# Samples' banded attention on TensorE: queries and probabilities stand still in four column strips, cached keys and values move, and cached keys are loaded with d first

## The chip, the cores and the metric

The kernel runs on one core of a Trainium2 chip. The metric is the device time of one execution in microseconds (us); TensorE's granted clock has two levels here, 2.4 GHz (shown as 1.00) and 1.2 GHz (0.50).

## The reference

One inference step of a two-layer decoder trunk, on 256 prompt tokens and on 8 samples with 4 new tokens each (288 token columns in all). In each layer a sliding-window attention group (8 query heads, 2 key/value heads of width 128, window 128) stands beside 4 retention heads; then an output projection and a SwiGLU block. The part that the change touches is the attention of the samples' 32 new tokens over 128 cached positions and over their own new positions:

```python
k_all = jnp.concatenate([cache_k_win[l].astype(k_s.dtype), k_s], axis=1)
v_all = jnp.concatenate([cache_v_win[l].astype(v_s.dtype), v_s], axis=1)
o_swa = _swa_attend(q_s[:, None], k_all[:, None], v_all[:, None], qpos_s, kpos_s, sinks[l], rel_bias)
...
s = jnp.einsum('bnqkgd,bnjkd->bnkgqj', qg, k).astype(jnp.float32) * (hd ** -0.5)
s = jnp.where(valid[None, :, None, None], s + bias[None], -1e30)
m = jnp.maximum(jnp.max(s, axis=-1, keepdims=True), sink)
p = jnp.exp(s - m)
p = p / (jnp.sum(p, axis=-1, keepdims=True) + jnp.exp(sink - m))
o = jnp.einsum('bnkgqj,bnjkd->bnqkgd', p.astype(v.dtype), v)
```

## The kernel before

Every large product (input projection, output projection, SwiGLU) is cut into *rounds*. A round is 256 output columns of a weight matrix by up to 2048 rows; it arrives as four loads `raw[0..3]`, issued by SyncE, and is worked off in eight slices j0 to j7. For each slice ScalarE writes `w_hi` (the weights rounded to fp32r), VectorE writes `w_lo` (what the rounding left), and TensorE makes twelve products of 288 columns (`products`, L976, L978, L980: hi x hi, hi weights x lo tokens, lo weights x hi tokens). A slice of `w_hi`/`w_lo` lives in one of four buffers, so the other engines run at most four slices ahead of TensorE.

Inside a layer there is a loop over four groups `g` (so eight groups in all). A group has four rounds r to r+3 (a retention head's q, k, v and gate), and between their slices, in an order written out by hand on each engine, stands everything else: the attention of two prompt heads (`scores(h)`, `transpose_probs(h)`, `values(h)`), the attention of two samples (batch entries 2g and 2g+1) with all 8 heads, and the retention of head g. `split(r, a, b)` on ScalarE and VectorE is their part of the slices a to b-1, `in_pair(r, ..., a, b)` is TensorE's. Work is handed over by semaphores, small results through PSUM banks 4 to 7, whose uses are listed in `BANK_USES`; `fill` waits until the bank's last reader is through, `filled` until it has been written, `copied` until it has been read.

The samples' attention in a group, before:

- GpSimd loads `kc` and `vc` (cached keys and values of two samples, positions on the partitions) with `load_group`.
- TensorE transposes `kc` behind `scores(0)` (L1090, bank use "kcT"), ScalarE copies the result to `kcT` (d on the partitions).
- Behind slice j0 of round r+1 TensorE makes the scores transposed, with the keys as standing weights and 16 query columns moving (L1103, "sampT"); ScalarE copies them to `samp_sT`.
- Behind `transpose_probs(0)` TensorE transposes them back (L1111) and adds the samples' own new keys (L1113): "samp_s", 64 rows of 160 columns. VectorE scales, adds biases, takes the maximum; ScalarE takes the exponential; VectorE normalises `samp_p`.
- TensorE transposes `samp_p` (L1128, L1129, "samp_pT"), ScalarE copies it out, and TensorE multiplies with the values as standing weights and 16 or 32 columns of probabilities moving (L1136, L1141, "samp_pv"). ScalarE and VectorE read that bank into `cat_hi` and `cat_lo`.
- Behind it, after slice j5 of round r+2, stands "state_q" (L1154): sixteen matmuls with 32-column weights `q_own` whose outputs lie in the four strips of 32 partitions, 256 columns of the retention state moving.

```python
                    for kv in range(KV):
                        nc.tensor.matmul(bank("samp_pv", 32, P, 32 * kv), v_tok_s[:, P * kv:P * kv + P],
                                         samp_pnT[:, 32 * kv:32 * kv + 32], start=(kv == 0), stop=False,
                                         skip_group_check=True)
                        for b in range(2):
                            c0 = 32 * kv + 16 * b
                            ins = nc.tensor.matmul(bank("samp_pv", 16, P, c0), vc[:, b, P * kv:P * kv + P],
                                                   samp_pT[:, c0:c0 + 16], start=False, stop=True,
                                                   skip_group_check=True)
                    is_filled(ins, "samp_pv")
                    in_pair(r + 2, 0, pair + 1, 5, 6)
                    pe.wait_ge(qr_ready, done + 1)
                    pe.wait_ge(state_loaded, done * 32 + 32)
                    fill("state_q")
```

At the start of the program GpSimd writes the bias table to memory (`bias_rows`), reads it back for the samples with 32 small loads (`bias_s`), waits for them, and then issues the copies of the two caches into the outputs (`new_ks`, `new_vs`, memory to memory).

## Time and profile before

| | |
|---|---|
| median of three runs | 2715.16 us (2713.46 to 2715.79) |
| the profiled execution's own time | 2715.43 us |
| its span, first to last instruction | 2713.9 us |
| TensorE matmuls busy | 2632.7 us, 97% of the span |
| VectorE busy | 1503.6 us, 55% |
| ScalarE busy | 1248.3 us, 46% |
| mean granted clock of TensorE | 0.992 |

Matmuls are pipelined, so the recorded durations overlap; what a block costs is read from the start of one row to the start of a later one. An fp32 matmul is recorded as two passes (x2), a transpose as one. In the timelines PE is TensorE's matmuls, PEld its weight loads, DVE VectorE, ACT ScalarE, POOL GpSimd.

### The profile page before, as it was taken

What the parts mean: (1) busy time and instruction counts of PE and PEld (TensorE: products, weight loads), DVE (VectorE), ACT (ScalarE), POOL (GpSimd) and SP (SyncE); (2) the same over time, 40 slices, a digit from 0 to 9 for tenths busy, and PEclk for the clock granted to TensorE, in tenths of its full rate; (3) what the DMA queues carried; (4) which work ended last, traced back from release to release, by engine and by line L of the source; (5) the groups of instructions that cost most, each with busy time, mean ns of one, the idle gap of its engine ahead of it and who ended that gap; (6) DMA issues with size and microseconds to landing.
All of it is one profiled execution on the core that took longest, in us unless ns stands there. A gap on an engine that the chain in (4) does not pass through costs nothing.

```text
span 2713.9 us, 53788 instructions
## 1 busy us (share of the span) xinstructions
PE 2632.7 (97%) x19722; PEld 2598.8 (96%) x19722; DVE 1503.6 (55%) x2387; ACT 1248.3 (46%) x2237; POOL 175.1 (6%) x219
## 2 busy tenths in 40 slices
PE   5899999999999999999999999999999999999997
PEld 4899999999999999999999999999999999999996
DVE  5456666655555555445455666666555555544545
ACT  3355555544444444444444555544444444444443
POOL 3400001100000000000010000010000000000000
PEclk9899999999999999999999999999999999999998
DMA  6845556555555555554556556555555555555554
GB/s 160 259 133 193 195 184 190 155 170 162 168 164 161 168 166 159 160 157 156 162 158 191 194 192 197 159 168 161 168 165 160 168 166 158 169 162 155 156 161 136
DMA packets 425971, 458.96 MB, mean 169 GB/s; under 512 B 16317, under 2 KB 414989, under 8 KB 425840
## 3 DMA queue, kind: packets, MB, share of 16 engines
q1 hardware_dynamic: 407488, 404.38, 48.4%
q0 software_dynamic: 14432, 48.36, 5.6%
q10 hardware_dynamic: 3984, 5.34, 0.6%
q8 instruction: 41, 0.67, 0.1%
q14 instruction: 26, 0.21, 0.0%
HBM read 434.54 MB, written 27.53 MB: 170 GB/s over the span
## 4 chain that ended last, share of the span: by engine, by line
PE 62%; issue 31%; DMA 2%; DVE 2%; DVEq 1%; ACT 1%; POOLq 1%; ACTq 0%; SPq 0%
PE ps L976 19%; PE ps L978 19%; PE ps L980 19%; DMA raw<-w_in 2%; DVE w_lo L646 1%; PE ps L1217 1%; PE ps L1226 1%; PE ps L1154 1%; DVE xg_lo L658 0%; PE ps L1175 0%; PE ps L993 0%; PE ps L1141 0%; PE ps L1205 0%; DVEq L906 0%; ACT w_hi L360 0%
## 5 line engine op out<-in xcount | busy, mean ns | idle before, releaser
L646 DVE TENSOR_TENSOR w_lo<-raw,w_hi 128x512 fp32r<-128x512 f32 x1572 | 1077.5, 695 | 924.7 <-ACT w_hi L360 908.6
L360 ACT ACTIVATE w_hi<-raw 128x512 fp32r<-128x512 f32 x1572 | 959.9, 620 | 1127.6 <-PE ps L980 1089.4
L976 PE MATMUL ps<-xg_hi,w_hi 128*128 128x288 f32 x4224 | 1267.4, 300 | 39.6 <-DVE w_lo L646 35.4
L980 PE MATMUL ps<-xg_hi,w_lo 128*128 128x288 f32 x4224 | 1248.8, 296 | 0.0
L978 PE MATMUL ps<-xg_lo,w_hi 128*128 128x288 f32 x4224 | 1248.3, 296 | 0.0
L976 PEld LDWEIGHTS ps<-xg_hi,w_hi 128*128 128x128 f32 x4224 | 797.7, 189 | 46.4 <-DVE w_lo L646 34.3
L978 PEld LDWEIGHTS ps<-xg_lo,w_hi 128*128 128x128 f32 x4224 | 797.0, 189 | 0.5
L980 PEld LDWEIGHTS ps<-xg_hi,w_lo 128*128 128x128 f32 x4224 | 797.1, 189 | 0.0
L976 PE MATMUL ps<-cat_hi,w_hi 128*128 128x288 f32 x1024 | 303.6, 296 | 15.4 <-DVE w_lo L646 15.4
L980 PE MATMUL ps<-cat_hi,w_lo 128*128 128x288 f32 x1024 | 303.2, 296 | 0.0
L978 PE MATMUL ps<-cat_lo,w_hi 128*128 128x288 f32 x1024 | 303.0, 296 | 0.0
L980 PE MATMUL ps<-hid_hi,w_lo 128*128 128x288 f32 x896 | 265.0, 296 | 0.0
L978 PE MATMUL ps<-hid_lo,w_hi 128*128 128x288 f32 x896 | 264.9, 296 | 0.0
L976 PE MATMUL ps<-hid_hi,w_hi 128*128 128x288 f32 x896 | 264.7, 295 | 0.0
L976 PEld LDWEIGHTS ps<-cat_hi,w_hi 128*128 128x128 f32 x1024 | 192.4, 188 | 18.4 <-issue 18.3
L978 PEld LDWEIGHTS ps<-cat_lo,w_hi 128*128 128x128 f32 x1024 | 192.8, 188 | 0.1
L980 PEld LDWEIGHTS ps<-cat_hi,w_lo 128*128 128x128 f32 x1024 | 192.2, 188 | 0.0
L978 PEld LDWEIGHTS ps<-hid_lo,w_hi 128*128 128x128 f32 x896 | 168.5, 188 | 0.0
L976 PEld LDWEIGHTS ps<-hid_hi,w_hi 128*128 128x128 f32 x896 | 168.3, 188 | 0.0
L980 PEld LDWEIGHTS ps<-hid_hi,w_lo 128*128 128x128 f32 x896 | 168.2, 188 | 0.0
L1300 POOL TENSOR_TENSOR sq_acc<-sq_acc,pair_tmp 128x288 f32<-128x288 f32 x32 | 27.2, 849 | 1813.0 <-ACT pair_tmp L380 1813.0
L658 DVE SCALAR_TENSOR_TENSOR xg_lo<-x_res,gains,xg_hi (+1 forms) x80 | 63.3, 835 | 62.4 <-ACT xg_hi L372 62.4
(200 smaller groups left out, 1242.4 us busy)
## 6 DMA issues: line engine op xcount, KB each, us to landing
raw<-w_gate_up SPq DMA_DIRECT2D x352, 512.0 KB, 3.6
raw<-w_in SPq DMA_DIRECT2D x178, 512.0 KB, 3.6
raw<-w_down SPq DMA_DIRECT2D x160, 512.0 KB, 3.7
raw<-w_o SPq DMA_DIRECT2D x64, 512.0 KB, 4.2
st<-state POOLq DMA_DIRECT2D x16, 1024.0 KB, 7.7
new_rs<-st POOLq DMA_DIRECT2D x16, 1024.0 KB, 5.9
raw<-w_down SPq DMA_DIRECT2D x32, 256.0 KB, 2.9
yT<-x_res ACTq DMA_DIRECT2D x4, 576.0 KB, 3.1
```

What stands on the lines that cost most here:

```text
L360: nc.scalar.activation(w_hi[q][:, 0:n, :], raw[s][:, n * (j % 2):n * (j % 2) + n, :], ACT.Copy).then_inc(hi_ready[q], 1)
L646: nc.vector.tensor_tensor(w_lo[q][:, 0:n, :], raw[s][:, n * (j % 2):n * (j % 2) + n, :], w_hi[q][:, 0:n, :].bitcast(F32), ALU.subtract).th ...
L658: ins = nc.vector.scalar_tensor_tensor(xg_lo[:, bass.ds(t + c, 1), :], x_res[:, bass.ds(t + c, 1), :], gains[:, norm, bass.ds(t + c, 1)], ...
L976: nc.tensor.matmul(out, w_hi[q][:, t, cols], x_hi[:, x, :], start=(k == 0), stop=False, skip_group_check=True)
L978: nc.tensor.matmul(out, w_hi[q][:, t, cols], x_lo[:, x, :], start=False, stop=False, skip_group_check=True)
L980: ins = nc.tensor.matmul(out, w_lo[q][:, t, cols], x_hi[:, x, :], start=False, stop=(k == kts - 1), skip_group_check=True)
L1154: ins = nc.tensor.matmul(bank("state_q", PAIR, NS, 0, NS * j), q_own[:, d, NS * b:NS * b + NS], st[:, 2 * b + d, :], start=(h + d == 0), s ...
L1217: ins = nc.tensor.matmul(bank("ret_st", PAIR, P, PAIR * d), kr_tok[:, b, P * d:P * d + P], vr_tok[:, b, :], start=(b == 0), stop=(b == 1))
L1226: ins = nc.tensor.matmul(bank(f"st{b}", PAIR, P, PAIR * d), k_own[:, b % OWN, P * d:P * d + P], v_stack[:], start=True, stop=True)
L1300: nc.gpsimd.tensor_tensor(sq_acc[:], sq_acc[:], pair_tmp[:, 0, :], ALU.add)
```

## The change

The attention of the two samples is turned round. Queries and probabilities become the standing weights, 32 columns wide, in four strips (a strip is 32 rows of the output: key/value head by sample, half of its rows meant for the other sample and not used), and keys and values move, 128 columns at a time.

- The cached keys come from memory with d first (a second input `cache_kT`, laid out before the launch), so `kc`, its four transposes and ScalarE's copy go.
- The transposed scores ("sampT"), their copy and the transpose back go. "samp_s" is 4 matmuls over the cached keys and 4 over the own keys, into 128 rows; the own mask now has the bias in it.
- "samp_pT" transposes 128 rows; "samp_pv" is 4 matmuls with `samp_pnT` (32 rows) and 4 with `samp_pT`, all into strips, with the tokens on the partitions.
- So a copy `samp_o` by ScalarE and a transpose "samp_oT" by TensorE are new; `cat_hi` and `cat_lo` are made from samp_oT.
- At the start 16 bias loads replace 32, and one addition on GpSimd follows them.

```diff
-                    pe.wait_ge(group_loaded, done * 48 + 48)
-                    fill("kcT")
-                    for b in range(2):
-                        for kv in range(KV):
-                            ins = nc.tensor.transpose(bank("kcT", P, P, PAIR * b + P * kv),
-                                                      kc[:, b, P * kv:P * kv + P], ident)
-                    is_filled(ins, "kcT")
                     in_pair(r, 0, pair, 6, 7)
                     scores(1)
                     in_pair(r, 0, pair, 7, 8)
-                    in_pair(r + 1, 1, pair, 0, 1)
-                    copied(pe, "kcT", layer, g)
-                    fill("sampT")
-                    for kv in range(KV):
-                        for b in range(2):
-                            c0 = 32 * kv + 16 * b
-                            ins = nc.tensor.matmul(bank("sampT", 16, P, c0), kcT[:, 2 * b + kv, :],
-                                                   samp_q[:, c0:c0 + 16], start=True, stop=True)
-                    is_filled(ins, "sampT")
-                    in_pair(r + 1, 1, pair, 1, 4)
+                    in_pair(r + 1, 1, pair, 0, 4)
                     transpose_probs(0)
-                    copied(pe, "sampT", layer, g)
+                    pe.wait_ge(group_loaded, done * 48 + 48)
                     fill("samp_s")
-                    steady(pe)
-                    nc.tensor.transpose(bank("samp_s", P, 64), samp_sT[:], ident)
-                    for kv in range(KV):
-                        ins = nc.tensor.matmul(bank("samp_s", NS, 32, P, 32 * kv), samp_q[:, 32 * kv:32 * kv + 32],
+                    for strip in range(4):
+                        kv, b = strip // 2, strip % 2
+                        nc.tensor.matmul(bank("samp_s", P, 32, 0, 32 * strip), samp_q[:, 32 * kv:32 * kv + 32],
+                                         kcT[:, 2 * b + kv, :], start=True, stop=True)
+                    for strip in range(4):
+                        kv = strip // 2
+                        ins = nc.tensor.matmul(bank("samp_s", NS, 32, P, 32 * strip), samp_q[:, 32 * kv:32 * kv + 32],
                                                kT[:, kv, NP:T], start=True, stop=True)
...
-                    nc.tensor.transpose(bank("samp_pT", 64), samp_p[:, 0:P], ident[0:64, 0:64])
-                    is_filled(nc.tensor.transpose(bank("samp_pT", 64, NS, 64), samp_p[:, P:P + NS],
-                                                  ident[0:64, 0:64]), "samp_pT")
+                    nc.tensor.transpose(bank("samp_pT", P), samp_p[:, 0:P], ident)
+                    is_filled(nc.tensor.transpose(bank("samp_pT", P, NS, P), samp_p[:, P:P + NS], ident), "samp_pT")
...
+                    for strip in range(4):
+                        nc.tensor.matmul(bank("samp_pv", P, 32, 0, 32 * strip), samp_pnT[:, 32 * strip:32 * strip + 32],
+                                         v_tok_s[:, P * (strip // 2):P * (strip // 2) + P], start=True, stop=False)
+                    for strip in range(4):
+                        kv, b = strip // 2, strip % 2
+                        ins = nc.tensor.matmul(bank("samp_pv", P, 32, 0, 32 * strip),
+                                               samp_pT[:, 32 * strip:32 * strip + 32], vc[:, b, P * kv:P * kv + P],
+                                               start=False, stop=True)
                     is_filled(ins, "samp_pv")
                     in_pair(r + 2, 0, pair + 1, 5, 6)

+                    copied(pe, "samp_pv", layer, g)
+                    fill("samp_oT")
+                    is_filled(nc.tensor.transpose(bank("samp_oT", P), samp_o[:], ident), "samp_oT")
...
-            for b in range(2):
-                for h in range(HEADS):
-                    row = (h // 4) * 32 + b * 16 + (h % 4) * DT
-                    pool.dma_start(bias_s[row:row + DT, 0:P],
-                                   shifted(h, 0, [[XLEN - 1, DT], [1, P]])).then_inc(bias_s_loaded, 16)
...
+            for strip in range(4):
+                for b in range(2):
+                    rows = slice(32 * strip + 16 * b, 32 * strip + 16 * b + 16)
+                    heads = 4 * (strip // 2)
+                    pool.dma_start(bias_s[rows, 0:P], shifted(heads, 0, [[P * XLEN, 4], [XLEN - 1, DT], [1, P]])
+                                   ).then_inc(bias_s_loaded, 16)
...
-                    for dst, src in ((kc, cache_k), (vc, cache_v)):
-                        pool.dma_start(dst[:], src[bass.ds(layer, 1), bass.ds(g * 2, 2)].rearrange(
-                            "l b w k d -> w (l b) (k d)")).then_inc(group_loaded, 16)
+                    pool.dma_start(kcT[:], cache_kT[bass.ds(layer, 1), bass.ds(g, 1)].rearrange(
+                        "l g d b k w -> d (l g b k) w")).then_inc(group_loaded, 16)
```

TensorE's order from scores(0) to the scores of the samples, before (ps is PSUM; L976 to L980 are the products; ISA rows wait for a semaphore; x4 means four such instructions):

```order
L1063 MATMUL ps<-kT,q_head 128x256
L1086 ISA
L296 ISA
L1090 MATMUL ps<-cst,kc 128x128 x4
L976 MATMUL ps<-xg_hi,w_hi 128x288
...
L1103 MATMUL ps<-samp_q,kcT 128x16 x4
...
L1070 MATMUL ps<-cst,probs_79 128x128 x3
L300 REGISTER_ALU
L296 ISA
L1111 MATMUL ps<-cst,samp_sT 64x128
L1113 MATMUL ps<-kT,samp_q 32x32 x2
```

The same stretch of the changed kernel (its lines are numbered anew: L977 to L981 are the products, L1064 the end of scores):

```order
L1064 MATMUL ps<-kT,q_head 128x256
L977 MATMUL ps<-xg_hi,w_hi 128x288
...
L1071 MATMUL ps<-cst,probs_78 128x128 x3
L1093 ISA
L301 ISA
L1097 MATMUL ps<-kcT,samp_q 32x128 x4
L1101 MATMUL ps<-kT,samp_q 32x32 x4
```

The transposes of kc and the matmuls on kcT no longer stand among the products; the scores over cached keys stand in samp_s, and the wait for the group's loads (L1093) moved there.

TensorE's order from samp_pv to the retention's state_q, before:

```order
L1136 MATMUL ps<-samp_pnT,v_tok_s 128x32
L1141 MATMUL ps<-samp_pT,vc 128x16 x2
L1136 MATMUL ps<-samp_pnT,v_tok_s 128x32
L1141 MATMUL ps<-samp_pT,vc 128x16 x2
...
L980 MATMUL ps<-xg_hi,w_lo 128x288
L1148 ISA
L296 ISA
L1154 MATMUL ps<-st,q_own 32x256 x16
```

And in the changed kernel (samp_o is ScalarE's copy of samp_pv):

```order
L1124 MATMUL ps<-v_tok_s,samp_pnT 32x128 x4
L1128 MATMUL ps<-vc,samp_pT 32x128 x4
...
L981 MATMUL ps<-xg_hi,w_lo 128x288
L305 REGISTER_ALU
L301 ISA
L1136 MATMUL ps<-cst,samp_o 128x128
L1138 ISA
L301 ISA
L1144 MATMUL ps<-st,q_own 32x256 x16
```

Six matmuls became eight in strips, and a wait for ScalarE (L305, L301) and a transpose stand ahead of state_q.

## Rows read from the trace of the kernel before

**Rows 1.** Page, busy us, share of the span, instructions of each engine.

```profile
PE 2632.7 (97%) x19722; PEld 2598.8 (96%) x19722; DVE 1503.6 (55%) x2387; ACT 1248.3 (46%) x2237; POOL 175.1 (6%) x219
```

**Rows 2.** Timeline, TensorE, first group: start us, us, engine, line, op, shape.

```profile
140.65 0.60 PE L1063 MATMUL ps<-kT,q_head 128*128 128x256 f32 x2
141.08 0.60 PE L1090 MATMUL ps<-cst,kc 128*128 128x128 f32 x4
141.44 0.38 PE L976 MATMUL ps<-xg_hi,w_hi 128*128 128x288 f32 x1
...
143.33 0.60 PE L1063 MATMUL ps<-kT,q_head 128*128 128x256 f32 x2
144.00 0.40 PE L976 MATMUL ps<-xg_hi,w_hi 128*128 128x288 f32 x1
```

**Rows 3.** Timeline, VectorE, same stretch; in brackets idle before, and its releaser.

```profile
141.64 0.15 DVE L720 COPY stats<-sink_p 128x1 f32 x1 [3.17 <-PE ps L1063]
...
143.26 1.29 DVE L646 TENSOR_TENSOR w_lo<-raw,w_hi 128x512 fp32r<-128x512 f32 x2
```

**Rows 4.** Timeline, TensorE, transposed scores of the samples, first group.

```profile
147.29 0.96 PE L1103 MATMUL ps<-samp_q,kcT 128*128 128x16 f32 x8
...
148.31 0.30 PE L978 MATMUL ps<-xg_lo,w_hi 128*128 128x288 f32 x1
```

**Rows 5.** Timelines of VectorE and TensorE, slice j3 of round r+1, second group.

```profile
220.87 0.68 DVE L646 TENSOR_TENSOR w_lo<-raw,w_hi 128x512 fp32r<-128x512 f32 x1
...
222.40 0.29 PE L976 MATMUL ps<-xg_hi,w_hi 128*128 128x288 f32 x1
```

**Rows 6.** Timeline, TensorE, samp_s, first group.

```profile
153.29 0.27 PE L1111 MATMUL ps<-cst,samp_sT 128*64 128x128 f32 x1
153.49 0.26 PE L1113 MATMUL ps<-kT,samp_q 128*32 128x32 f32 x4
153.68 0.40 PE L976 MATMUL ps<-xg_hi,w_hi 128*128 128x288 f32 x1
```

**Rows 7.** Timeline, TensorE, around samp_pT, first group.

```profile
166.47 0.29 PE L980 MATMUL ps<-xg_hi,w_lo 128*128 128x288 f32 x1
...
166.95 0.40 PE L976 MATMUL ps<-xg_hi,w_hi 128*128 128x288 f32 x1
```

**Rows 8.** Timeline, TensorE, around samp_pv, first group.

```profile
170.10 0.29 PE L980 MATMUL ps<-xg_hi,w_lo 128*128 128x288 f32 x1
170.33 0.40 PE L1136 MATMUL ps<-samp_pnT,v_tok_s 32*128 32x32 f32 x2
170.66 0.62 PE L1141 MATMUL ps<-samp_pT,vc 128*128 128x16 f32 x4
...
172.01 0.38 PE L976 MATMUL ps<-xg_hi,w_hi 128*128 128x288 f32 x1
```

**Rows 9.** Chain that ended last, state_q of two groups: start, us, what.

```profile
173.85 1.86 PE ps L1154 x32
...
244.88 1.86 PE ps L1154 x32
```

**Rows 10.** Timelines of ScalarE and VectorE, reading samp_pv, first group.

```profile
172.34 0.29 ACT L519 ACTIVATE cat_hi<-ps 128x32 f32 x2 [1.28 <-PE ps L1141]
...
172.84 0.33 DVE L823 TENSOR_TENSOR cat_lo<-ps,cat_hi 128x32 f32 x2 [2.58 <-ACT cat_hi L519]
```

**Rows 11.** Timeline, GpSimd, first bias load and first cache copy.

```profile
72.10 0.52 POOL L1344 DMA_DIRECT2D bias_s<-bias_rows  x1 [32.61 <-DMA bias_rows<-setup_rows]
...
92.19 0.53 POOL L1351 DMA_DIRECT2D new_ks<-cache_k  x1 [1.71 <-DMA bias_s<-bias_rows]
```

**Rows 12.** Chain that ended last, first weight load behind the cache copies.

```profile
93.62 17.03 DMA raw<-w_in
```

**Rows 13.** Stretches: window, length, busy us (x instructions) per engine, granted clock, DMA share, GB/s.

```profile
107.90:112.10 4.20, 0.05 (x2) 0.02 (x1) 0.76 (x2) 1.42 (x3) 0.00 (x0) 0.92 1.12 320
112.10:118.20 6.10, 6.10 (x25) 6.10 (x26) 2.43 (x4) 1.48 (x3) 3.98 (x5) 0.50 0.91 252
```

More of the change, by code:

```diff
@@ L81 @@
     "pre": (("rms_mix", 4), ("k_tok", 7), ("v_tok", 5), ("v_tok_s", 7)),
-    "group": (("s0", 4), ("kcT", 5), ("s1", 4), ("sampT", 6), ("pT0", 5), ("samp_s", 6), ("pT1", 5),
-              ("pv0", 6), ("pv1", 7), ("samp_pT", 5), ("samp_pv", 4), ("state_q", 6), ("o0", 6), ("o1", 7), ("kr_tok", 5),
+    "group": (("s0", 4), ("s1", 4), ("pT0", 5), ("samp_s", 6), ("pT1", 5),
+              ("pv0", 6), ("pv1", 7), ("samp_pT", 5), ("samp_pv", 4), ("samp_oT", 7), ("state_q", 6), ("o0", 6), ("o1", 7), ("kr_tok", 5),
               ("kr_copies", 4), ("ret_s", 5), ("vr_tok", 4), ("vr_copies", 5), ("ret_st", 4),
@@ L161, in hybrid_trunk @@
         biasT = over("biasT", [P, 2, NP])
-        kc = over("kc", [P, 2, PAIR])
+        kcT = over("kcT", [P, 4, P])
         vc = over("vc", [P, 2, PAIR])
-        samp_sT = over("samp_sT", [P, 64])
         state_o = nc.alloc_sbuf_tensor_at("state_o", [P, PAIR], F32, offset=at[0])
-        samp_p = over("samp_p", [64, P + NS])
-        samp_pT = over("samp_pT", [P, 64])
-        samp_pnT = over("samp_pnT", [NS, 64])
+        samp_o = nc.alloc_sbuf_tensor_at("samp_o", [P, P], F32, offset=at[0])
+        samp_p = over("samp_p", [P, P + NS])
+        samp_pT = over("samp_pT", [P, P])
+        samp_pnT = over("samp_pnT", [NS, P])
         samp_q = over("samp_q", [P, 64])
@@ L189, in hybrid_trunk @@
         q_head = over("q_head", [P, 2, NP])
-        kcT = over("kcT", [P, 4, P])
+        at[0] += (OWN * PAIR - 2 * NP) * 4
         q_own = nc.alloc_sbuf_tensor_at("q_own", [P, 2, DB * (NS + DT)], F32, offset=at[0])
@@ L209, in table, with samp_heads @@
             return cst[0:parts, a:b]
+        def samp_heads(kv):
+            rows = bank("samp_oT", 64, P, 64 * kv).rearrange("p (x n) -> p x n", n=16)
+            return rows[:, 0:4:3, :].rearrange("p b (h t) -> p b h t", h=4)
         ident, ones, eps, cos, sin = (table(n) for n in ("ident", "ones", "eps", "cos", "sin"))
@@ L457, in _ @@
                     split(r + 1, 0, 1)
-                    filled(act, "kcT", layer, g)
-                    copy_out(kcT[:], "kcT", 512)
                     def exponentials(h):
@@ L483, in _ @@
                     exponentials(1)
-                    filled(act, "sampT", layer, g)
-                    copy_out(samp_sT[:], "sampT", 64)
                     split(r + 1, 4, 6)
@@ L511, in _ @@
                     filled(act, "samp_pT", layer, g)
-                    copy_out(samp_pT[:], "samp_pT", 64, done=False)
-                    copy_out(samp_pnT[:], "samp_pT", 64, NS, 64)
+                    copy_out(samp_pT[:], "samp_pT", P, done=False)
+                    copy_out(samp_pnT[:], "samp_pT", P, NS, P)
                     split(r + 2, 7, 8)
@@ L516, in _ @@
                     filled(act, "samp_pv", layer, g)
+                    copy_out(samp_o[:], "samp_pv", P)
+                    filled(act, "samp_oT", layer, g)
                     steady(act)
@@ L823, in _ @@
                         ins = nc.vector.tensor_tensor(
-                            where[0], bank("samp_pv", 32, P, 32 * h).rearrange("p (b h t) -> p b h t", b=2, h=4),
-                            where[1].bitcast(F32), ALU.subtract)
-                    ins.then_inc(bank_read[BANK_OF["samp_pv"]], 1)
+                            where[0], samp_heads(h), where[1].bitcast(F32), ALU.subtract)
+                    ins.then_inc(bank_read[BANK_OF["samp_oT"]], 1)
                     dve.sem_inc(group_used, 1)
@@ L1134, in _ @@
                     fill("samp_pv")
-                    for kv in range(KV):
-                        nc.tensor.matmul(bank("samp_pv", 32, P, 32 * kv), v_tok_s[:, P * kv:P * kv + P],
-                                         samp_pnT[:, 32 * kv:32 * kv + 32], start=(kv == 0), stop=False,
-                                         skip_group_check=True)
-                        for b in range(2):
-                            c0 = 32 * kv + 16 * b
-                            ins = nc.tensor.matmul(bank("samp_pv", 16, P, c0), vc[:, b, P * kv:P * kv + P],
-                                                   samp_pT[:, c0:c0 + 16], start=False, stop=True,
-                                                   skip_group_check=True)
+                    steady(pe)
+                    for strip in range(4):
[6 more added lines that the diff above has]
+                                               start=False, stop=True)
                     is_filled(ins, "samp_pv")
                     in_pair(r + 2, 0, pair + 1, 5, 6)
+                    copied(pe, "samp_pv", layer, g)
+                    fill("samp_oT")
+                    is_filled(nc.tensor.transpose(bank("samp_oT", P), samp_o[:], ident), "samp_oT")
                     pe.wait_ge(qr_ready, done + 1)
@@ L1242, in _ @@
                     sum_partitions("gnorm", layer, [rot_tmp[:, v, :] for v in range(2)], g)
-                copied(pe, "samp_pv", layer, RH - 1)
+                copied(pe, "samp_oT", layer, RH - 1)
                 pe.wait_ge(cat_ready, layer * RH + RH - 1)
```

64 lines of the change are left out of this document (35 added, 29 removed).

## The prediction

> **What bounds the kernel now.** I read the page first: TensorE is busy 97% of the span [rows 1]. So a change pays only by what it takes out of TensorE's queue, and only where no other engine stands behind the saving. Then the timeline of TensorE in the first group of layer 0 (the groups recur every 71 us, 173.85 to 244.88 in [rows 9], eight in all) gives what each block of the samples' attention costs as start to start, because recorded durations overlap. Its large products set the scale: twelve of them and the 0.22 of a 128-column score matmul fit between 141.44 and 143.33, so one takes 0.13 us [rows 2]. A lone 256-column fp32 matmul takes 0.43 (140.65 to 141.08), in two passes of 0.215; a 128-column pass is half of that, 0.107.
>
> Last I looked for places where TensorE waits inside a group. There is one: the slice after scores(1) should start at 143.33 + 0.43 = 143.76 and starts at 144.00 [rows 2]. What it waits for is VectorE, which began at 141.64, when scores(0) was complete, ran the head's softmax steps and reached the w_lo of that slice at 143.26 [rows 3]. That chain starts when scores(0) ends and contains nothing of the samples.
>
> **The change part by part**, per group, on TensorE.
>
> 1. *Four transposes of kc go* (0.36: 141.08 to 141.44, [rows 2]). They stand behind scores(0), ahead of the slice that waits at 144.00. VectorE's chain is released by scores(0), so the slice still starts at 144.00 and the wait grows from 0.24 to 0.60. I count nothing. If the chain were not the limit it would be worth at most 8 x 0.36 = 2.9 us; that end stays in the range.
>
> 2. *The four transposed-score matmuls go* (8 passes of 16 columns). From their start at 147.29 to the second product behind them at 148.31 is 1.02, of which one product's 0.13 stays: 0.89 goes [rows 4]; the first product behind a block of short matmuls is itself spaced wider, and that goes too. What is late next: w_lo of slice j3 of the same round. In the second group it ends at 220.87 + 0.68 = 221.55 and TensorE starts that slice at 222.40, a lead of 0.85 [rows 5]. TensorE comes 0.89 earlier and needs 0.05 from the end of a w_lo to its start (as at 144.00), so it waits 0.09. VectorE's steps up to there hang on scores(0) and scores(1), as in point 1, so they do not move. Gain 0.80.
>
> 3. *samp_s*: before, one transpose and two matmuls, 153.29 to 153.68, 0.39 [rows 6]. After: 8 passes of 128 columns and 8 of 32 over four strips. The trace has the same form: L1154 (32 passes of 256 columns, 32-column weights, four strips) takes 1.86 [rows 9], 0.058 a pass against 0.215 alone, so four run side by side. Entering strips costs 0.10 (153.29 + 0.107 to 153.49) and leaving about 0.10. A round of 32-column passes is about 0.045 (the two rounds of L1113 and the exit fill 153.49 to 153.68). So 0.10 + 0.11 + 0.11 + two of 0.045 + 0.10 = 0.51: +0.12.
>
> 4. *samp_pT*: 166.47 + 0.13 to 166.95 is 0.35 [rows 7]. After, a full 128-column transpose (0.107), the entry (0.10), a second (0.107), the exit (0.10): 0.41, +0.06.
>
> 5. *samp_pv*: 170.10 + 0.13 to 172.01 is 1.78 [rows 8]; narrow outputs, but every pass pays for loading a 128-column weight. After: entry 0.09, two rounds of 128 columns with 32-row weights (0.12 each, a little for the staggered starts), the change from 32 to 128 rows (170.33 to 170.66, less two passes that take 0.16 together: about 0.17), two rounds of 0.12, exit 0.10: 0.84. Gain 0.93.
>
> 6. *samp_oT*: one more transpose, +0.11. It waits for ScalarE's copy of samp_pv. ScalarE stood idle 1.28 before it read samp_pv [rows 10]; the block is 0.93 shorter, so it is still ready 0.3 ahead. Its copy (about 0.3) with two hand-overs of 0.2 ends 0.7 behind the block, and TensorE has twelve products, 1.6, in front of the transpose: covered with 0.9 to spare. Without that cover 0.7 would show, 5.6 us over eight groups. Queued behind ScalarE's new wait is the copy of state_q, which waits for TensorE's later matmuls anyway. VectorE already stood 2.58 for cat_hi [rows 10]; cat_hi now comes about one slice later relative to samp_pv, but the w_lo behind it is needed only after state_q, the retention keys and two slices.
>
> Sum: -0.80 + 0.12 + 0.06 - 0.93 + 0.11 = -1.44 a group, 8 x 1.44 = 11.5 us.
>
> Costed at nothing: the copies of kcT and samp_sT that ScalarE loses, and VectorE's operations on 128 instead of 64 partitions (same columns, one fewer operation and drain before the exponential). Both are off TensorE's path; if they gave TensorE anything it would be through the 0.24 wait, which they do not feed. The load of kcT replaces that of kc, same bytes, issued by GpSimd behind the group before, as now.
>
> *Start of the program.* GpSimd issues 32 small bias loads from 72.10, then the copies of the two caches at 92.19 [rows 11]. With 16 loads, these copies start up to 10 us earlier. They are not free: SyncE's load of a weight chunk issued at 93.62 takes 17.03 to land behind them [rows 12], TensorE then idles 4.2 (107.90 to 112.10) and its granted clock stands at 0.50, the 1.2 GHz level, for the 6.1 us that follow, where 25 products take 6.10 instead of 3.3, 2.8 us more [rows 13]. Moved, the collision remains. The first chunk caught is issued between 0 and one chunk's period (24 products, 3.2 us) behind the copies; here it was 1.4. So the idle time becomes 4.2 + 1.4 minus that lag: 2.4 to 5.6. The clock may stay up (-2.8) or be low for as long again (+2.8). Taken at nothing, with bounds of about -4.6 and +4.2.
>
> The profiled execution took 2715.43, 0.27 above the median of the runs. 2715.43 - 11.5 = 2703.9; for the median **2703.6 us**.
>
> **The rivals.**
>
> *The strips take turns.* Then each of the 24 passes of 128 columns a group costs 0.107. samp_s: 0.10 + 0.86 + 0.24 + 0.10 = 1.30 (+0.91); samp_pv: 0.09 + 1.71 + 0.17 + 0.10 = 2.07 (+0.29). With the other terms: -0.80 + 0.91 + 0.06 + 0.29 + 0.11 = +0.57, 8 x 0.57 = 4.6 us slower, 2719.7 for the median. It decides from 0.027 + 1.44/24 = 0.087 a pass upward. Against it: 0.058 for passes twice as long [rows 9]. Chance 0.05.
>
> *Weight loads show between the short passes.* These passes last half as long as L1154's, so they hide half as much loading. A group has 8 rounds of four passes; if each showed a load as an entry does, at most 0.10 [rows 6], the gain falls by 0.8 a group: 5.1 us left, 2710.3. Against it: L1154's 0.058 is only 0.004 above a quarter of 0.215 [rows 9]. Chance 0.07. The Trainium skill ("TensorE: Matmul & The Clock Gate", Part 3) says that a weight load overlaps running matmuls only if it goes to other row groups; all four strips use the same rows, so by it 32 loads a group of about 27 ns each (its columns over 1.2) would show, an estimate of 6.8 us less gain and 2710.7. The L1154 row disagrees: no room for 27 ns in 0.004.
>
> *A wait takes the place.* If w_lo of j3 came as late as before relative to TensorE's new start, up to all of step 2 would be lost (0.80 x 8 = 6.4, 2710.3); half of it, 2707.1. For it: that lead is only 0.85. Against it: VectorE's order is unchanged and nothing is added before it. Likewise for ScalarE at samp_oT. Chance 0.09.
>
> *The start moves.* As above, 2699.3 to 2708.1 with the gain intact. Chance 0.15 for more than 2 us either way.
>
> *As forecast*, 2701 to 2706.5: 0.64.
>
> **How the numbers follow.** Within 0.2%, 5.4 us, a measurement can't tell this kernel from no change; so faster means under 2709.7. The forecast, the start and half of the loads and most of the waits lie there: 0.64 + 0.15 + 0.03 + 0.05 = 0.87. Slower (over 2720.6) only if strips take turns and the start goes badly: 0.03. Same: 0.10. The range takes in the start's lower bound nearly whole and the waits above: 2698.5 to 2710.
>
> **What would show it.** In the changed profile: the group's period 71.04 down to about 69.6; L1154's neighbours, samp_s near 0.5 and samp_pv near 0.85 start to start, with four passes starting within 0.03; the wait before the slice after scores(1) grown to 0.6, so that the transposes' 0.36 is not to be found; no idle time at samp_oT; the copies of the caches some 5 to 10 us earlier with a stall of 2.4 to 5.6 behind them. The prediction is wrong if passes of different strips start 0.1 apart, if TensorE idles more than 0.2 at j3, or if the samples' transposes turn out to take two passes in a strip.

## The result, and the profile after

The changed kernel takes **2696.18 us** (median of four runs, 2695.52 to 2699.87); the kernel before, run beside it, 2715.47 (2713.46 to 2716.37). The ratio is 0.9936, with a 95% interval of 0.9922 to 0.9951: 19.3 us faster. The forecast was 2703.6 with a range of 2698.5 to 2710: the direction was right, the gain is 7.8 us larger than forecast, and the time lies below the range.

The page of the changed kernel answers [rows 1]: busy time, share, instructions of each engine.

```profile
PE 2617.7 (97%) x19754; PEld 2577.8 (96%) x19754; DVE 1501.4 (56%) x2387; ACT 1244.2 (46%) x2229; POOL 165.7 (6%) x204
```

TensorE's timeline of the first group: start us, us, engine, line, operation, shape, in brackets idle time before and its releaser. These rows answer [rows 2, 6, 7, 8].

```profile
140.21 0.38 PE L1063 MATMUL ps<-kT,q_head 128*128 128x128 f32 x2
...
142.67 0.60 PE L1064 MATMUL ps<-kT,q_head 128*128 128x256 f32 x2
143.77 0.40 PE L977 MATMUL ps<-xg_hi,w_hi 128*128 128x288 f32 x1 [0.51 <-DVE w_lo L648]
...
152.27 0.43 PE L1097 MATMUL ps<-kcT,samp_q 128*32 128x128 f32 x8
152.51 0.24 PE L1101 MATMUL ps<-kT,samp_q 128*32 128x32 f32 x8
152.68 0.40 PE L977 MATMUL ps<-xg_hi,w_hi 128*128 128x288 f32 x1
...
165.45 0.30 PE L981 MATMUL ps<-xg_hi,w_lo 128*128 128x288 f32 x1
165.58 0.27 PE L1116 MATMUL ps<-cst,samp_p 128*128 128x128 f32 x1
165.69 0.27 PE L1117 MATMUL ps<-cst,samp_p 128*32 128x128 f32 x1
165.72 0.38 PE L977 MATMUL ps<-xg_hi,w_hi 128*128 128x288 f32 x1
165.94 0.30 PE L979 MATMUL ps<-xg_lo,w_hi 128*128 128x288 f32 x1
...
169.08 0.42 PE L1124 MATMUL ps<-v_tok_s,samp_pnT 32*32 32x128 f32 x8
169.43 0.43 PE L1128 MATMUL ps<-vc,samp_pT 128*32 128x128 f32 x8
169.79 0.40 PE L977 MATMUL ps<-xg_hi,w_hi 128*128 128x288 f32 x1
...
171.48 0.27 PE L1136 MATMUL ps<-cst,samp_o 128*128 128x128 f32 x1
```

The reader is to see eight passes of 128 columns (L1097) inside 0.24 us, and eight (L1128) inside 0.36 with their exit; a wait of 0.51 in front of 143.77; and the transpose at 171.48 without any wait. The chain that ended last gives the group's period, 240.94 - 171.75 = 69.19 against 71.03 in [rows 9]:

```profile
171.75 1.86 PE ps L1144 x32
...
240.94 1.86 PE ps L1144 x32
```

To see where the rest came from, I took the start of the same slice in both timelines, over the whole program (us; a stretch runs to the start of the next one. SwiGLU and down projection start with the second of their rounds here, so their first round counts with the stretch ahead; the last stretch ends at the start of the last slice):

| stretch | before | change, layer 0 | change, layer 1 |
|---|---|---|---|
| start, to the first group | 130.87 | -0.22 | |
| the four groups | 283.9 | -7.39 | -7.38 |
| output projection | 115.4 | **+3.39** | **+3.38** |
| SwiGLU | 562.5 | -0.09 | -0.10 |
| down projection | 282.0, 277.4 | **-5.70** | **-5.79** |
| second layer's start; the end | | -0.11 | +0.60 |

The sum is -19.4, the difference of the spans (2713.9 and 2694.5). The groups give 14.8 of it, not 11.5; and 4.7 come from two projections that the change does not touch. Two things happen there. One is a wait. VectorE's `w_lo` after a residual add, and GpSimd's second addition in `add_squares` (squares of the new residual, L1302 before and L1292 after), start within 0.1 us of each other, and which comes first has changed places. Timelines of before, output projection and then down projection:

```profile
462.10 0.68 DVE L646 TENSOR_TENSOR w_lo<-raw,w_hi 128x512 fp32r<-128x512 f32 x1
462.09 1.35 POOL L1302 TENSOR_TENSOR sq_acc<-sq_acc,pair_tmp 128x288 f32<-128x288 f32 x1 [0.23 <-issue]
...
1192.66 0.83 POOL L1302 TENSOR_TENSOR sq_acc<-sq_acc,pair_tmp 128x288 f32<-128x288 f32 x1
1192.75 1.28 DVE L646 TENSOR_TENSOR w_lo<-raw,w_hi 128x512 fp32r<-128x512 f32 x1
1194.17 0.37 PE L976 MATMUL ps<-cat_hi,w_hi 128*128 128x288 f32 x1 [1.15 <-DVE w_lo L646]
```

The same places after:

```profile
455.14 0.83 POOL L1292 TENSOR_TENSOR sq_acc<-sq_acc,pair_tmp 128x288 f32<-128x288 f32 x1
455.23 1.29 DVE L648 TENSOR_TENSOR w_lo<-raw,w_hi 128x512 fp32r<-128x512 f32 x1
456.57 0.40 PE L977 MATMUL ps<-cat_hi,w_hi 128*128 128x288 f32 x1 [0.32 <-DVE w_lo L648]
...
1186.68 0.68 DVE L648 TENSOR_TENSOR w_lo<-raw,w_hi 128x512 fp32r<-128x512 f32 x1
1186.67 1.34 POOL L1292 TENSOR_TENSOR sq_acc<-sq_acc,pair_tmp 128x288 f32<-128x288 f32 x1 [0.23 <-issue]
1187.50 0.37 PE L977 MATMUL ps<-cat_hi,w_hi 128*128 128x288 f32 x1 [0.56 <-DVE w_lo L648]
```

When the addition goes out 0.14 after the first one it is 0.09 ahead of `w_lo`, and `w_lo` takes 1.28 instead of 0.68, for which TensorE waits. When it goes out 0.23 after, the two start together, `w_lo` takes its 0.68 and the addition pays (1.35 instead of 0.83). The Trainium skill ("SBUF — State Buffer", section "Who interferes with whom") says that a VectorE instruction with two SBUF inputs contends with a GpSimd instruction that reads SBUF, and that the order of issue decides which of them is blocked. The rows agree: whichever is second loses, `w_lo` 0.60 and the addition 0.52.

The other is the pace. Slices that wait for nothing took 1.600 us in both projections before, and 1.587 (output) and 1.590 on average (down) after; in the SwiGLU part 1.593 in both kernels.

### The profile page after: what moved, and what is told of

Its sections match the earlier page's. It is cut to its first block, busy times and chain, and to the rows that moved or that the text cites. A ratio compares the mean times of both kernels' runs of the same rounds, so it can differ in the third digit from the quotient of the medians.

```text
span 2694.5 us, 53805 instructions
## 1 busy us (share of the span) xinstructions
PE 2617.7 (97%) x19754; PEld 2577.8 (96%) x19754; DVE 1501.4 (56%) x2387; ACT 1244.2 (46%) x2229; POOL 165.7 (6%) x204
## 4 chain that ended last, share of the span: by engine, by line
PE 59%; issue 32%; DVE 3%; DMA 2%; DVEq 2%; ACT 1%; POOLq 1%; ACTq 0%; SPq 0%
PE ps L977 18%; PE ps L979 18%; PE ps L981 18%; DMA raw<-w_in 2%; DVE w_lo L648 1%; DVEq L907 1%; DVE xg_lo L660 1%; ACT w_hi L365 1%; ACT xg_hi L377 1%; PE ps L1207 1%; PE ps L1216 1%; PE ps L1144 1%; POOLq L1293 0%; PE ps L1165 0%; PE ps L994 0%
## 5 line engine op out<-in xcount | busy, mean ns | idle before, releaser
L977 PE MATMUL ps<-xg_hi,w_hi 128*128 128x288 f32 x4224 | 1268.4, 300 | 38.9 <-DVE w_lo L648 35.1
L981 PE MATMUL ps<-xg_hi,w_lo 128*128 128x288 f32 x4224 | 1250.2, 296 | 0.0
L977 PEld LDWEIGHTS ps<-xg_hi,w_hi 128*128 128x128 f32 x4224 | 798.5, 189 | 49.8 <-DVE w_lo L648 35.9
L981 PEld LDWEIGHTS ps<-xg_hi,w_lo 128*128 128x128 f32 x4224 | 797.9, 189 | 0.0
L977 PE MATMUL ps<-cat_hi,w_hi 128*128 128x288 f32 x1024 | 303.7, 297 | 11.1 <-DVE w_lo L648 11.1
L981 PE MATMUL ps<-cat_hi,w_lo 128*128 128x288 f32 x1024 | 301.6, 295 | 0.0
L977 PE MATMUL ps<-hid_hi,w_hi 128*128 128x288 f32 x896 | 263.8, 294 | 0.0
L981 PE MATMUL ps<-hid_hi,w_lo 128*128 128x288 f32 x896 | 263.7, 294 | 0.0
L977 PEld LDWEIGHTS ps<-cat_hi,w_hi 128*128 128x128 f32 x1024 | 192.5, 188 | 17.4 <-issue 10.3
L981 PEld LDWEIGHTS ps<-cat_hi,w_lo 128*128 128x128 f32 x1024 | 192.4, 188 | 0.0
L981 PEld LDWEIGHTS ps<-hid_hi,w_lo 128*128 128x128 f32 x896 | 168.4, 188 | 0.0
L977 PEld LDWEIGHTS ps<-hid_hi,w_hi 128*128 128x128 f32 x896 | 168.4, 188 | 0.0
```

The costliest lines, as they stand in the source:

```text
L977: nc.tensor.matmul(out, w_hi[q][:, t, cols], x_hi[:, x, :], start=(k == 0), stop=False, skip_group_check=True)
L981: ins = nc.tensor.matmul(out, w_lo[q][:, t, cols], x_hi[:, x, :], start=False, stop=(k == kts - 1), skip_group_check=True)
```

## The experiments

**Empty instructions in GpSimd's program.** The change makes GpSimd's program shorter. This run gives it the old length again.

```diff
+            for _ in range(12):
+                steady(pool)
             with pool.Fori(0, DEPTH) as layer:
```

> The changed kernel with 12 empty semaphore increments more in GpSimd's program, ahead of its layer loop; that program is then as long as before the change up to its loops over add_squares. Theory A (placement: where those loops lie in GpSimd's program decides whether the second add of a pair goes out 0.14 or 0.23 us behind the first, and so whether it stands ahead of or behind VectorE's urgent w_lo): the gaps swap back, short (0.14) in the down projection and long (0.23 or more) in the output projection. Then the output projection gets back 3.4 us a layer and the down projection loses 5.8 a layer: 2696.2 - 6.8 + 11.5 = about 2700.9. The groups stay as in the changed kernel. Rival B (the moved tiles or the earlier timing of the groups set it): nothing moves, 2696.2.

Measured: 2697.13 us (ratio 0.9936, 0.9920 to 0.9953). The gaps swapped exactly as expected, 0.14 in all down projection pairs and 0.23 or more in all output projection pairs, and the waits with them. TensorE's list of waits (us in total, times, longest) has no `w_lo` in this run's first output projection, and in its first down projection:

```profile
PE ps L977 <- DVE w_lo L648: 7.9, 7, 1.2
```

The changed kernel has in the same two:

```profile
PE ps L977 <- DVE w_lo L648: 2.1, 8, 0.3
...
PE ps L977 <- DVE w_lo L648: 3.7, 7, 0.6
```

The list shows less than the slices lose (2.1 of some 4.0 in the output projection): a product is recorded at 0.30 and the next one starts 0.13 behind it, so each wait is recorded about 0.17 short, and the first product behind it is spaced wider. So twelve instructions that do nothing decide which engine loses. But the time did not rise by 4.7 as I had written. Against the changed kernel the output projections gained 4.0 and 4.2, the down projections lost 4.4 and 4.1: the swap is worth nearly nothing on balance, and beside it some 4.5 us remain that these waits do not explain (the projections of this run are 0.6 to 1.7 shorter than before's, with the same waits). That is the pace.

**Four or twenty empty instructions in the kernel before.**

> The kernel before with 4 empty semaphore increments in GpSimd's program ahead of its layer loop, and nothing else. Theory A with a period of 16 instructions (12 fewer are 4 more): the gaps between the two adds swap as they did in the changed kernel, short in the output projection (TensorE loses about 4.2 a layer there to 0.47 and 0.1 a round), long in the down projection (about 4.3 a layer gained); in all about 2715 but for the start. Theory A with a longer period: gaps as before the change. Either way no attention term moves.

> The kernel before with 20 empty semaphore increments in GpSimd's program ahead of its layer loop, instead of the 4 that made both gaps short. Theory A with a period of 32 instructions (20 more are 12 fewer): the gaps of the changed kernel, short in the output projection and long in the down projection. Otherwise another pair. The waits of TensorE follow the gaps: about 4.1 us a layer where the gap of the output projection is short, 4.2 where that of the down projection is.

Measured: 2722.27 and 2724.68 (single profiled runs). Neither period holds: both gaps are short (0.14) in both runs. The output projection loses 3.86 a layer each time, the down projection changes by at most 0.05, no other stretch by more than 1.2 but the start. What in GpSimd's instruction stream costs the 0.09 us is left open; that its length decides is shown.

**Two small operations between the two additions**, so that the second one is always late.

```diff
+        spare = sb("spare", [P, 8])
         cat_hi = sb("cat_hi", [P, KT, T], F32R)
...
                 pool.drain()
+                for _ in range(2):
+                    nc.gpsimd.memset(spare[:], 0.0)
+                    pool.drain()
                 nc.gpsimd.tensor_tensor(sq_acc[:], sq_acc[:], pair_tmp[:, 1, :], ALU.add)
```

> The changed kernel with two memsets of a spare tile of 8 columns, each with its drain, between the first and the second add of add_squares, in both loops (they compute nothing that is used). Theory A (the second add collides with VectorE's first w_lo when it goes out ahead of it): the second add now starts behind that w_lo in both loops, the w_lo takes 0.68 instead of 1.28, and TensorE's wait of about 0.44 in each of the 16 output projection rounds goes; the down projection stays good. 2696.2 - 6.8 = about 2689.4. Rival B (TensorE waits there for something else, a transfer or ScalarE): 2696 as now. If the extra operations delay the hand-over of pair_tmp to ScalarE so far that it counts, slower than 2696.

> The kernel before with the same two memsets and drains between the two adds, and nothing else. Theory A: the down projection loses its 0.57 a residual add and what hangs on it, 11.5 us in all, the output projection stays: 2715.5 - 11.5 = about 2704.0. So more than a third of what the whole change gained could be had without touching the attention. Rival B: 2715.5.

Measured: in the changed kernel 2685.79 (ratio 0.9900, 0.9883 to 0.9916), in the kernel before 2702.95 (0.9957, 0.9941 to 0.9974). In the changed kernel the output projections fall by 4.0 us each, and no `w_lo` is waited for there; the down projections stay within 0.15. The profiled execution (2684.10) beat the expected 2689.4 by 5.3; of these 3.9 are the program's start, which varies between executions, and 1.2 the output projections, expected at 6.8 and measured at 8.0. In the kernel before, the down projections fall by 6.1 and 5.8. TensorE's waits in its first down projection, before and with the memsets:

```profile
PE ps L976 <- DVE w_lo L646: 7.7, 7, 1.2
...
PE ps L977 <- DVE w_lo L647: 3.7, 7, 0.6
```

The collision is shown; it is a bystander's cost that the kernel had before as well. But this edit does two things: `spare` also moves `cat_hi` and what lies behind it by 32 bytes. A run below moves the tiles alone and gets 1.9 and 1.6 in the down projections, so the collision's share is 4.2 in each, 8.4 in all. That the time came near the expected 2704.0 is partly luck: 11.5 had been expected of the collision alone.

**The four transposes behind scores(0), put back.**

```diff
                     scores(0)
+                    pe.wait_ge(group_loaded, done * 48 + 48)
+                    fill("s1")
+                    for b in range(4):
+                        nc.tensor.transpose(bank("s1", P), kcT[:, b, :], ident)
```

> The changed kernel with four transposes of kcT put back behind scores(0), where the kernel before had its four of kc (nothing reads what they write). Theory A (the slice behind scores(1) waits for VectorE's chain, which scores(0) releases, so the four were hidden): from scores(0) to that slice nothing changes, the wait in front of it shrinks by up to 0.36, and the profiled time stays within 0.5 us of 2696.0. Rival C (the removed transposes are part of the gain that the sum over the groups missed): 0.36 a group, 2.9 us more.

Measured: 2705.14, and slice j7 1.0 later a group. Both theories missed, because the edit was bad: `s1` shares its bank with `s0`, so the transposes waited for VectorE to read scores(0), which the old ones never did:

```profile
141.26 0.66 PE L1090 MATMUL ps<-cst,kcT 128*128 128x128 f32 x4 [1.13 <-DVE probs L725]
```

The next run uses the bank of `pT0` (`fill("pT0")`), as the old transposes did.

> The changed kernel with four transposes of kcT put back behind scores(0) (nothing reads what they write), now in the PSUM bank that the old ones used (the one of pT0), so that they wait only for what the old ones waited for. Theory A (the slices j6 and j7 behind scores(0) and scores(1) wait for VectorE's chain, so the four were hidden): the start of j7 behind scores(0) stays as it is, 0 a group, profiled time within 0.5 us of 2696.0 but for the program's start. Rival C: 0.36 a group, 2.9 us more over the eight groups.

```profile
139.67 0.60 PE L1064 MATMUL ps<-kT,q_head 128*128 128x256 f32 x2
140.11 0.60 PE L1090 MATMUL ps<-cst,kcT 128*128 128x128 f32 x4
140.46 0.38 PE L977 MATMUL ps<-xg_hi,w_hi 128*128 128x288 f32 x1
...
143.02 0.40 PE L977 MATMUL ps<-xg_hi,w_hi 128*128 128x288 f32 x1
```

Measured: 2696.91. From scores(0)'s second matmul to slice j7 it is 143.02 - 139.67 = 3.35, as in the kernel before (140.65 to 144.00, [rows 2]), and 3.34 in the changed kernel (0.22 behind 140.21, to 143.77). The groups differ by 0.04 a layer. The four transposes were free, as theory A says.

**64-row transposes added to samp_pT.**

```diff
+                    nc.tensor.transpose(bank("samp_pT", 64), samp_p[0:64, 0:P], ident[0:64, 0:64])
+                    nc.tensor.transpose(bank("samp_pT", 64, NS, P), samp_p[0:64, P:P + NS], ident[0:64, 0:64])
                     nc.tensor.transpose(bank("samp_pT", P), samp_p[:, 0:P], ident)
```

> The changed kernel with the two 64-row transposes of the kernel before put ahead of the two 128-row ones in samp_pT (on the first 64 rows; what they write is written again by the full ones). Theory D (a pass over 64 rows among passes over 128 costs an entry and an exit of about 0.1 each, so samp_pT became cheap because its rows became 128): the two cost 0.11 + 0.03 of passes plus about 0.2 to 0.25 for the changes of rows, +0.35 to 0.4 a group, about 3 us. Rival E (samp_pT became cheap for another reason, such as the wait for the probabilities): two transposes cost what the 128-row ones cost, 0.22 at most, 1.8 us.

```profile
162.94 0.29 PE L981 MATMUL ps<-xg_hi,w_lo 128*128 128x288 f32 x1
163.16 0.27 PE L1116 MATMUL ps<-cst,samp_p 64*128 64x64 f32 x1
163.27 0.22 PE L1117 MATMUL ps<-cst,samp_p 64*32 64x64 f32 x1
163.41 0.33 PE L1118 MATMUL ps<-cst,samp_p 128*128 128x128 f32 x1
163.58 0.27 PE L1119 MATMUL ps<-cst,samp_p 128*32 128x128 f32 x1
163.61 0.38 PE L977 MATMUL ps<-xg_hi,w_hi 128*128 128x288 f32 x1
```

Measured: slice j3 is 0.40 later a group, 3.2 us over the eight (profiled time 2696.71, with a start 2.5 shorter). The first 64-row pass starts 0.22 behind a product where a 128-row transpose starts 0.13 behind (165.45 to 165.58): theory D. The Trainium skill ("TensorEngine Tiling (Array Packing)", section "Key Properties") says that changing the tiling mode drains TensorE; the 64-row passes agree. The 128-row pass with 32 weight columns in the same rows shows no such cost (163.58 to 163.61).

**Eight more passes, all in one strip.**

```diff
+                    for b in range(4):
+                        nc.tensor.matmul(bank("samp_s", P, 32), samp_q[:, 0:32], kcT[:, b, :], start=True, stop=True)
                     for strip in range(4):
```

> The changed kernel with four more matmuls (eight passes of 128 columns) at the head of samp_s, all into column strip 0, whose output the regular ones write again. If passes of one strip follow each other at 0.107: +0.86 a group at samp_s, 6.9 us in all, against the 0.24 that eight such passes take when they are spread over four strips. If strips give nothing (passes take turns anyhow, and samp_s is short for another reason), +0.24 as for the regular ones.

The first and the last of the eight (L1096), first group:

```profile
153.90 0.95 PE L1096 MATMUL ps<-kcT,samp_q 128*32 128x128 f32 x7
...
154.69 0.27 PE L1096 MATMUL ps<-kcT,samp_q 128*32 128x128 f32 x1
```

Measured: +0.85 a group (2705.16), read at the slice behind. Eight passes that take turns in one strip cost 0.85; eight over four strips take 0.24 (152.27 to 152.51). The strips give a factor of 3.5.

**Whose is the pace?** Three kernels profiled once more, unchanged.

> The kernel before, unchanged, profiled once more. In the output and the down projection its slices that wait for nothing took 1.600 us, those of the changed kernel 1.587. Theory F (the pace belongs to a program): 1.600 again. Rival G (the pace falls out differently in every execution): another value between 1.587 and 1.600, and 0.6 to 0.9 us a layer less in the output projection, about 1.5 less in the down projection.

> The changed kernel, unchanged, profiled once more. Theory F: slices that wait for nothing at 1.587 in the output projection, 1.591 in the down projection, as in its first profile. Rival G: another pace, up to 1.600, and then up to 0.9 and 1.5 us a layer more.

> The kernel before with the two memsets between the adds, profiled once more. TensorE's program is that of the kernel before, yet its slices took 1.587 and 1.589. Theory F: the same again, so GpSimd's program sets TensorE's pace. Rival G: may be 1.600.

Measured: 2715.2, 2693.95 and 2702.14. Each projection came out within 0.2 us of its first profile, the kernel before within 0.01, at 1.600 again. So the pace belongs to a program (theory F), but the kernel before with the memsets, whose TensorE program is unchanged, kept 1.587 too. What it shares with the changed kernel is that `cat_hi`, `cat_lo`, `hid_hi` and `hid_lo`, which TensorE moves in these two projections and nowhere else, lie elsewhere: `bias_s` has changed its width, or `spare` lies ahead of them.

```diff
+        spare = sb("spare", [P, 8])
         cat_hi = sb("cat_hi", [P, KT, T], F32R)
```

The changed kernel gets `[P, 24]` in the same place.

> The kernel before with an unused tile of 32 bytes a partition ahead of cat_hi, and nothing else, so that cat_hi, cat_lo, hid_hi and hid_lo (what TensorE moves in the output and the down projection) lie 32 bytes further, at a multiple of 64 as in the changed kernel. Theory H (TensorE's pace follows from where the moving tile lies): the pace of slices that wait for nothing goes from 1.600 to about 1.587, so 0.85 a layer less in the output projection and about 1.7 in the down projection, 5 us in all; the gaps between the adds stay as before. Rival F2 (the pace comes from GpSimd's loops or from TensorE's program): 1.600, no change.

> The changed kernel with an unused tile of 96 bytes ahead of cat_hi, and nothing else: cat_hi and its neighbours lie 32 bytes past a multiple of 128, as in the kernel before. Theory H: the pace goes from 1.587 to 1.600, 0.6 to 0.85 a layer more in the output projection, 1.4 to 1.7 in the down projection, 4 to 5 us in all. Rival F2: no change.

The first product of a round and of the next (96 products) in the output projection, kernel before with the 32 bytes:

```profile
440.02 0.29 PE L977 MATMUL ps<-cat_hi,w_hi 128*128 128x288 f32 x1
...
452.71 0.29 PE L977 MATMUL ps<-cat_hi,w_hi 128*128 128x288 f32 x1
```

and without them:

```profile
440.61 0.29 PE L976 MATMUL ps<-cat_hi,w_hi 128*128 128x288 f32 x1
...
453.41 0.29 PE L976 MATMUL ps<-cat_hi,w_hi 128*128 128x288 f32 x1
```

Measured: 12.69 instead of 12.80 a round. 32 unused bytes made the kernel before 5.2 us shorter in the projections (0.85 twice, 1.92, 1.63; 2709.87 in all); 96 made the changed kernel 3.9 longer there (0.47 twice, 1.38, 1.53; 2701.17), at 1.600. Theory H holds for these tiles. Two last runs go on top of the memsets. The first moves `xg_hi` and `xg_lo` together with the weights behind them (an unused tile `[P, 16]` ahead of `xg_hi`), the second the weights alone (the same tile ahead of `w_hi`); `spare` is made wider, so that in the first `cat_hi` keeps its own place modulo 128, and in the second its distance to the weights, as in the changed kernel.

> The changed kernel with the two memsets between the adds, and 64 bytes ahead of xg_hi, so that xg_hi and xg_lo (what TensorE moves everywhere else) lie where cat_hi lies in the changed kernel relative to 128; cat_hi keeps its place relative to 128. Theory H: slices of the SwiGLU part go from 1.593 to about 1.587, 352 of them a layer, 2.3 us a layer, and those of the input projection and the groups likewise, about 1.2 a layer: 7 us less than with the memsets alone, about 2679. Rival F2: 2686 as with the memsets alone.

> The changed kernel with the two memsets between the adds and with 64 bytes ahead of the w_hi and w_lo tiles, so that the weights lie 64 bytes past a multiple of 128 away from all four moving tiles (xg_hi, xg_lo, cat_hi, cat_lo, and hid). Theory J (the pace follows from the distance of moving tile and weight tile, modulo 128: 0 gave 1.593, 32 gave 1.600, 64 gave 1.587, 96 gave 1.590 in the kernels so far): all slices at 1.587; the SwiGLU part 2.3 us a layer shorter, the input projection and the groups 1.2, the output projection 0.2; about 7 us less than with the memsets alone, 2679. Rival K (the moving tile's own place counts, and xg's place is as it was): the SwiGLU part stays at 1.593, 2686.

A round of the SwiGLU part with the weights moved alone:

```profile
761.60 0.30 PE L979 MATMUL ps<-xg_hi,w_hi 128*128 128x288 f32 x1
...
774.29 0.30 PE L979 MATMUL ps<-xg_hi,w_hi 128*128 128x288 f32 x1
```

and with the memsets alone:

```profile
761.48 0.29 PE L978 MATMUL ps<-xg_hi,w_hi 128*128 128x288 f32 x1
...
774.23 0.29 PE L978 MATMUL ps<-xg_hi,w_hi 128*128 128x288 f32 x1
```

Measured: the first 2689.46 (0.9914, 0.9900 to 0.9927), with 1.593 in all three parts: the SwiGLU part kept its pace although `xg` had moved, and the output projection went from 1.587 to 1.593 although `cat_hi` lay where it had lain, modulo 128. So theory H as I had put it fell. The second 2684.43 (0.9892, 0.9875 to 0.9909): 1.587 in the SwiGLU part, 2.32 us a layer less, as theory J says. Of the 1.2 a layer expected of the groups and the input projection the groups gave 0.16, and the input projection nothing that stands out from the varying start, so the total did not come down to 2679. Most of their slices that wait for nothing stayed at 1.593 (60 of 68 in the input projections, 50 of 74 in the groups) at the same distance, and so did 49 of 126 in the output projections: theory J holds for the SwiGLU part, and not for every slice. This second run is the fastest of all versions, though its interval overlaps that of the memsets alone.

## Why the prediction was right, and where it was wrong

- *kcT's transposes, 0.* Right, and shown: put back, they cost nothing. The wait at j7 was 0.51, forecast at 0.6.
- *sampT, -0.80.* Measured -0.90 (j1 -0.81, j2 -0.09). The wait of 0.09 at j3 did not come. In the second group `w_lo` ends at 218.56 + 0.68 = 219.24 and the slice starts at 219.44, so 0.20 of the lead of 0.85 [rows 5] is left, where I had counted it down to nothing. TensorE did come 0.89 earlier, counted from scores(0), but VectorE came 0.24 earlier too. Before, one step of its softmax chain (L730) took 0.47 in this group, as it took 0.35 to 0.52 in five of the eight; in the other three it took 0.23, and the lead there was 1.10. After, it takes 0.23 in all eight, and 0.19 to 0.21 are left. So [rows 5] came from a group with a late VectorE, and was read as if it held for all. Why the step was long there is open.

```profile
214.15 0.47 DVE L730 TENSOR_SCALAR stats<-stats 128x2 f32<-128x2 f32 x1
...
212.09 0.23 DVE L732 TENSOR_SCALAR stats<-stats 128x2 f32<-128x2 f32 x1
...
218.56 0.68 DVE L648 TENSOR_TENSOR w_lo<-raw,w_hi 128x512 fp32r<-128x512 f32 x1
...
219.44 0.29 PE L977 MATMUL ps<-xg_hi,w_hi 128*128 128x288 f32 x1
```

The first of these rows is of the kernel before, the others are of the changed kernel; all are of the second group.

- *samp_s, +0.12.* +0.13. *samp_oT, +0.11.* +0.12, without a wait. *samp_pv, -0.93.* -0.98.
- *samp_pT, +0.06.* Measured **-0.22**, the one term of the wrong sign. "The entry (0.10), a second (0.107), the exit (0.10)" was the error: a 128-row transpose with 32 weight columns needs no entry and no exit. From the product ahead to the second product behind it is 0.49 after (165.45 to 165.94); less two products of 0.13 that is 0.23, and two passes alone are 0.21. Before it was 0.71 (166.47 in [rows 7] to 167.18, the row below). What cost time was the 64 rows of before, and that cost goes.

```profile
167.18 0.29 PE L978 MATMUL ps<-xg_lo,w_hi 128*128 128x288 f32 x1
```

- *The sum of a group, -1.44.* -1.85; over eight groups 14.8 instead of 11.5, 3.3 us short.
- *The start, nothing.* -0.2 in the first profile, -2.9 in the second: it varies between executions, within the bounds given (the kernel before, profiled twice, differs by 1.6). The cache copies went out 4.5 earlier (87.7 against 92.19 in [rows 11]), a little less than the 5 to 10 forecast; the stall behind them is 4.11 at 108.67.
- *Nothing outside the groups and the start.* This is the step that failed: the products that the change leaves alone were taken to keep their time, without a reason, and the sum has no term for them. The change shortens GpSimd's program and moves the tiles behind `bias_s`. The first cost 4.0 and 4.2 in the output projections and gave 4.4 and 4.1 back in the down projections; the second gave between 3.9 and 5.2.

So of the 7.9 us that the profile gained beyond the forecast (19.4 against 11.5), 3.3 are terms of the group, samp_pT above all, and about 4.5 the place of tiles. It took both to leave the range: without the 3.3 the time would have been 2699.5, without the 4.5 it would have been 2700.7, and the range begins at 2698.5. That the swap of the collisions added so little is luck: two losses of some 4 us a layer happen to cancel. The rivals stayed away: strips run side by side, no weight load shows between short passes (the second pass of each strip starts with L1097's eight inside 0.24), no wait took the place. Small slips in the working change nothing: the twelve products between 141.44 and 143.33 come out at 0.139 each and not 0.13, samp_pv's gain at 0.94 and not 0.93, and the times of the rivals count from the profiled 2703.9, those of the strips from the median.

## What to carry to other kernels

Before costing an edit at the places it touches, list what it moves elsewhere: the address of every tile behind one that changes size, and the length of every instruction stream. When operations of two engines that hold each other up start 0.1 us apart, an edit elsewhere can turn their order, as twelve empty instructions did here; put the one that nobody waits for well behind, as two tiny operations did here for 8 us of the output projections. Read a small block from the operation ahead of it to the second one behind, because part of its cost can show there: samp_pT takes 0.14 to the next start and 0.23 read this way. And read a lead or a wait in every pass of a loop, not in one: the lead of 0.85 was 1.10 in three other groups.

## What the hardware showed that was not expected

TensorE's pace depends on the distance between the tile that moves and the weights. Worked out from the kernels' allocations, with distances from `w_hi0` to the moving tile modulo 128 bytes, a slice of twelve products of 288 columns that waits for nothing takes:

| distance mod 128 | slice, us | where |
|---|---|---|
| 0 | 1.593 | SwiGLU, every kernel but the last; all parts of the run that moved xg with the weights |
| 32 | 1.600 | both projections before, also with the empty instructions; after with the 96 bytes |
| 64 | 1.587, in part 1.593 | 1.587: output projection after, before with 32 bytes, and the last run's SwiGLU part; both: see below |
| 96 | 1.590 (1.588 and 1.592 in turn) | projections with the memsets in the changed kernel |

At 0 and 32 the slices keep to one pace. At 64 there are two: half of the slices of the down projection after run at 1.593, hence its 1.590, and so do most of the last run's input projection and groups. What decides between the two, and why the distance matters, is open. And GpSimd's loop of two additions issues its second one 0.14 or 0.23 us behind the first depending on how many instructions stand ahead of the loop, the same in every later pass through it.
